# Attention heads 3 to 7: scores over 64 rows, position as a bias of the exponential

### What does this kernel compute?

```python
def alibi_slopes(n_heads):
    return 2.0 ** (-8.0 * jnp.arange(1, n_heads + 1, dtype=jnp.float32) / n_heads)
...
        dist = qpos[:, None] - key_pos[None, :]
        causal = dist >= 0
        bias = -slopes[:, None, None] * dist.astype(f32)
        s = jnp.einsum('bhmqd,bhmkd->bhmqk', qb, k) + bias[None, :, None]
        s = jnp.where(causal, s, -jnp.inf)
        p = jax.nn.softmax(s, axis=-1)
        a = p[:, :, 0] - lam_full * p[:, :, 1]
        return jnp.einsum('bhqk,bhkd->bhqd', a, vf)
...
    o = head_rms(o) * (1.0 - lam_init)
```

### What does the change do?

In heads 3 to 7 (HAUG = 3) the score matmuls contract only the 64 rows of the map, map 0 on partitions 0 to 63 and map 1 on 64 to 127. The position becomes a bias for each key inside the exponential, which GpSimd computes into `kb` ahead of each head; it is taken relative to a position of the query block, and what depends on the query alone cancels in the softmax. The mask of whole tiles becomes `Vo`, a copy of the odd V tiles scaled by 0 or 1 (with the ones column), which the last key tile of each query tile uses in place of V. VectorE writes `Vo` in a second pass over each block of V. The position loads for heads 3 to 7 are dropped. Heads 0 to 2 stay as they were.

```diff
@@ -548,11 +548,15 @@
     ms = AA.take([128, 4], F32)
     rs4 = AA.take([128, 4], F32)
     abf = AA.take([128, 4, 128], BF16)
+    Vo = AA.take([128, NPAIR, 130], BF16)
+    kb = [AA.take([128, 4, NT], F32) for _ in range(2)]
 
     kaug_ld = sig('kaug_ld')
     qaug_ld = [sig('qaug_ld%d' % m) for m in range(4)]
     wd_ld = [[sig('wd_ld%d%d' % (s, j)) for j in range(3)] for s in range(2)]
     t_one = sig('t_one')
+    t_vo = sig('t_vo')
+    t_kb = sig('t_kb')
     t_pj = sig('t_pj')
     t_kv = sig('t_kv')
     t_s = sig('t_s')
@@ -566,11 +570,13 @@
     t_at = sig('t_at')
     BLK = ['k0', 'v0', 'q0', 'k1', 'v1', 'q1', 'k2', 'v2', 'k3', 'v3', 'q2', 'k4', 'v4', 'k5', 'v5', 'q3', 'k6', 'v6', 'k7', 'v7']
     MEND = (8, 24, 48, 80)
+    HAUG = 3
     FIRST = 54
     UPF = 7
 
     def kv(h, b):
-        return 32 * h + sum(1 if x[0] == 'v' else 2 for x in BLK[:b + 1])
+
+        return 32 * h + 8 * max(0, h - HAUG) + sum(1 if x[0] == 'v' and h < HAUG else 2 for x in BLK[:b + 1])
 
     def kvn(h, name):
         return kv(h, BLK.index(name))
@@ -697,6 +703,9 @@
             if h:
                 e.wait_ge(t_av.h, 80 * (h - 1) + 52 + 4 * c)
             t_kv.on(e.tensor_copy(out=Vg[:, 4 * c:4 * c + 4, 0:128], in_=bk.rearrange("p (j d) -> p j d", j=4)))
+            if h >= HAUG:
+                t_kv.on(e.tensor_scalar(out=Vo[:, 2 * c:2 * c + 2, 0:128], in0=bk.rearrange("p (j d) -> p j d", j=4)[:, 1:4:2, :],
+                                        scalar1=fe, scalar2=None, op0=ALU.mult))
         elif kind == 'k':
             if h:
                 e.wait_ge(t_s.h, 80 * (h - 1) + 52 + 4 * c)
@@ -1016,20 +1025,35 @@
             t_cm.on(e.affine_select(out=blk, in_=blk, pattern=[[0, 2], [1, 128]], compare_op=ALU.is_ge, fill=0.0, base=0,
                                     channel_multiplier=-1))
 
+        def key_bias(h):
+            sl = 2.0 ** -(h + 1)
+            if h >= 2:
+                e.wait_ge(t_e.h, 80 * (h - 1))
+            for m in range(4):
+                t_kb.on(e.tensor_scalar(out=kb[h % 2][:, m, :], in0=pp[:, PP_KPOS:PP_KPOS + NT], scalar1=pp[:, PP_Q512 + m:PP_Q512 + m + 1],
+                                        scalar2=sl, op0=ALU.subtract, op1=ALU.mult))
+
         for h in range(8):
+            if h == 1:
+                e.wait_ge(m_t.h, 64)
+                e.wait_ge(m_o[0].h, 16 * 32)
+                e.wait_ge(m_o[1].h, 16 * 32)
+                t_vo.on(e.tensor_copy(out=Vo[:, :, 128:129], in_=fe.unsqueeze(1).broadcast_to([128, NPAIR, 1])))
             if 0 < h < 7:
                 e.wait_ge(t_pj.h, 20 * h)
             if h < 7:
                 load_wd(e, h + 1)
+            if HAUG <= h + 1 < 8:
+                key_bias(h + 1)
             for m in range(4):
                 for i in range(8 * m, 8 * m + 8, 2):
                     mask(80 * h + MEND[m] - 8 + i - 8 * m)
-                if h < 7:
+                if h + 1 < HAUG:
                     e.wait_ge(t_s.h, 80 * h + MEND[m])
                     load_qaug(e, h + 1, m)
-                elif m == 0:
+                elif h == 7 and m == 0:
                     load_wm(e, 0, range(3))
-                elif m == 2:
+                elif h == 7 and m == 2:
                     load_wm(e, 0, (3,))
 
     def attn_pe(e):
@@ -1038,13 +1062,16 @@
             c0 = col0(m, i)
             if i == 0:
                 e.wait_ge(t_kv.h, kvn(h, 'q%d' % m))
-                e.wait_ge(qaug_ld[m].h, 32 * (h + 1))
+                if h < HAUG:
+                    e.wait_ge(qaug_ld[m].h, 32 * (h + 1))
             if i % 4 == 0 and i // 8 == m:
                 e.wait_ge(t_kv.h, kvn(h, 'k%d' % (i // 4)))
             if T >= 2:
                 e.wait_ge(t_e.h, T - 1)
             for a in range(2):
                 KTx, QTx = (KTb, QTb) if a else (KTa, QTa)
+                if h >= HAUG:
+                    KTx, QTx = KTx[64 * a:64 * a + 64], QTx[64 * a:64 * a + 64]
                 bk = bank(2 * (T % 2) + a)
                 ins = e.matmul(bk[:, c0:512], lhsT=KTx[:, i * 128:(i + 1) * 128], rhs=QTx[:, m * 512 + c0:(m + 1) * 512],
                                start=True, stop=True)
@@ -1059,16 +1086,19 @@
             if T == 0:
                 e.wait_ge(t_kv.h, kv(0, UPF - 1))
                 e.wait_ge(t_one.h, 1)
+            if T == 80 * HAUG:
+                e.wait_ge(t_vo.h, 1)
             if i == 0 and hm:
                 e.wait_ge(t_oc.h, 3 * hm - 1)
             e.wait_ge(t_e.h, T + 1)
             dg = masked(T)
             u0 = c0 // 128 + (1 if dg else 0)
             for u in range(u0, 4):
+                vals = Vo[:, i // 2, 0:129] if h >= HAUG and i == 8 * m + 2 * u + 1 else Vg[:, i, 0:129]
                 for a in range(2):
                     if i == 0 and hm and u == 3 and a == 0:
                         e.wait_ge(t_oc.h, 3 * hm)
-                    ins = e.matmul(oreg(a, u), lhsT=Pb[T % 3][:, a, u * 128:(u + 1) * 128], rhs=Vg[:, i, 0:129],
+                    ins = e.matmul(oreg(a, u), lhsT=Pb[T % 3][:, a, u * 128:(u + 1) * 128], rhs=vals,
                                    start=(i == 0 and (u == u0 or (u == 3 and a == 0))), stop=(i == 8 * m + 2 * u + 1),
                                    skip_group_check=True)
             if not dg:
@@ -1114,8 +1144,14 @@
             e.wait_ge(t_s.h, T + 1)
             if T >= 3:
                 e.wait_ge(t_av.h, T - 2)
-            t_e.on(e.activation(out=Pb[T % 3][:, :, c0:512], in_=psum[:, 2 * (T % 2):2 * (T % 2) + 2, c0:512],
-                                func=AF.Exp, scale=0.125))
+            if h >= HAUG:
+                if m == 0 and i == 0:
+                    e.wait_ge(t_kb.h, 4 * (h - HAUG + 1))
+                t_e.on(e.activation(out=Pb[T % 3][:, :, c0:512], in_=psum[:, 2 * (T % 2):2 * (T % 2) + 2, c0:512],
+                                    func=AF.Exp, scale=0.125, bias=kb[h % 2][:, m, i:i + 1]))
+            else:
+                t_e.on(e.activation(out=Pb[T % 3][:, :, c0:512], in_=psum[:, 2 * (T % 2):2 * (T % 2) + 2, c0:512],
+                                    func=AF.Exp, scale=0.125))
             hm = closing_at(T, 8)
             if hm is not None:
                 closing(hm)
@@ -1287,7 +1323,7 @@
                     if it < 4 and j == 2:
                         e.wait_ge(t_at.h, 16 * (29 + m))
                     if it == 1 and j == 3:
-                        e.wait_ge(t_kv.h, 256)
+                        e.wait_ge(t_kv.h, kv(7, 19))
                     for kc in range(8):
                         if j < 2:
                             rhs = hT[:, kc, 8 * m:8 * m + 7:2, 4:132]
```

### Where does the old version spend its time?

One profiled execution on the slowest core, in us unless ns is written; L12 is line 12 of the kernel. 1 busy time (PEld: TensorE's weight loads), 2 busy tenths in 40 slices (PEclk: granted clock), 3 DMA queues, 4 the chain that ended last, 5 costly groups with the idle time before them and its releaser, 6 DMA issues.

```text
span 1927.8 us, 43482 instructions; the slowest of 8 cores (1918.4 to 1927.8 us)
## 1 busy us (share of the span) xinstructions
PE 1838.3 (95%) x14818; PEld 1153.1 (60%) x14818; DVE 849.4 (44%) x1614; ACT 1008.9 (52%) x1631; POOL 503.0 (26%) x861
## 2 busy tenths in 40 slices
PE   4699999999999999999999999999999999999998
PEld 3578778867666766667676766444444444444443
DVE  5867767754444444444535353222235040312216
ACT  5677667657677767677776767211134203021134
POOL 2246656630101111111011010222211505142240
PEclk9799999999999999999999999999999999999999
DMA  9721531210101010101000010322178512222004
GB/s 251 209 33 34 84 59 30 49 34 8 21 7 24 7 21 10 21 10 21 10 14 18 5 26 10 69 44 43 24 173 177 97 35 44 44 45 44 1 14 162
DMA packets 103523, 97.96 MB, mean 51 GB/s; under 512 B 74936, under 2 KB 75704, under 8 KB 103184
## 3 DMA queue, kind: packets, MB, share of 16 engines
q0 software_dynamic: 22528, 41.74, 13.1%
q1 hardware_dynamic: 80784, 53.44, 10.5%
HBM read 111.97 MB, written 8.39 MB: 62 GB/s over the span
## 4 chain that ended last, share of the span: by engine, by line
PE 88%; DVE 5%; issue 3%; DMA 2%; ACT 1%; SPq 0%; POOL 0%; DVEq 0%; ACTq 0%; POOLq 0%
PE psum L1298 12%; PE psum L1455 11%; PE psum L1443 11%; PE psum L1049 11%; PE psum L1071 11%; PE psum L676 6%; PE psum L673 5%; PE psum L795 5%; PE psum L482 4%; PE psum L1369 3%; PE psum L678 3%; PE psum L812 2%; DMA big<-big 1%; DMA big<-xl 1%; DVE big L517 1%
## 5 line engine op out<-in xcount | busy, mean ns | idle before, releaser
L1117 ACT ACTIVATE big<-psum 128x1024 bf16<-128x1024 f32 (+3 forms) x640 | 561.9, 895 | 217.7 <-PE psum L1049 138.4
L1049 PE MATMUL psum<-big 128*128 128x512 bf16 (+3 forms) x1280 | 339.8, 347 | 2.9 <-ACT big L1117 2.8
L1071 PE MATMUL psum<-big 128*128 128x129 bf16 x4096 | 332.4, 220 | 0.0
L1071 PEld LDWEIGHTS psum<-big 128*128 128x128 bf16 x4096 | 274.9, 98 | 89.1 <-issue 0.6
L1466 ACT ACTIVATE big<-psum 128x512 f32<-128x512 f32 x128 | 76.4, 597 | 308.6 <-PE psum L1443 305.7
L1016 POOL TENSOR_SCALAR_AFFINE_SELECT big<-big 128x256 bf16<-128x256 bf16 x128 | 55.6, 435 | 695.3 <-ACT big L1117 695.3
L1492 DVE TENSOR_TENSOR big<-psum,big 128x512 f32<-128x512 f32 x128 | 88.4, 690 | 335.0 <-PE psum L1455 335.0
L1298 PE MATMUL psum<-big 128*128 128x512 bf16 x1024 | 222.1, 379 | 0.0
L1443 PE MATMUL psum<-big 128*128 128x512 bf16 x1024 | 221.7, 379 | 0.0
L1455 PE MATMUL psum<-big 128*128 128x512 bf16 x1024 | 221.7, 379 | 0.0
L1418 POOL TENSOR_TENSOR big<-big 128x512 bf16<-128x512 f32 x128 | 133.5, 1043 | 194.4 <-ACT big L1466 194.4
(11 more groups left out here) (141 smaller groups left out, 2181.7 us busy)
## 6 DMA issues: line engine op xcount, KB each, us to landing
big<-xl SPq DMA_DIRECT2D x48, 512.0 KB, 9.2
big<-w POOLq DMA_DIRECT2D x8, 2048.0 KB, 15.5
big<-w_blk POOLq DMA_DIRECT2D x48, 256.0 KB, 4.8
out<-big SPq DMA_DIRECT2D x16, 512.0 KB, 2.7
big<-w_vo POOLq DMA_DIRECT2D x8, 512.0 KB, 11.1
big<-w_am POOLq DMA_DIRECT2D x16, 256.0 KB, 6.3
big<-big SPq DMA_TRANSPOSE x172, 2.4
big<-vb SPq DMA_DIRECT2D x5, 512.0 KB, 8.7
```

Of the source, the lines that this page charges most:

```text
L1049: ins = e.matmul(bk[:, c0:512], lhsT=KTx[:, i * 128:(i + 1) * 128], rhs=QTx[:, m * 512 + c0:(m + 1) * 512], start=True, stop=True)
L1071: ins = e.matmul(oreg(a, u), lhsT=Pb[T % 3][:, a, u * 128:(u + 1) * 128], rhs=Vg[:, i, 0:129], start=(i == 0 and (u == u0 or (u == 3 and a ...
L1117: t_e.on(e.activation(out=Pb[T % 3][:, :, c0:512], in_=psum[:, 2 * (T % 2):2 * (T % 2) + 2, c0:512], func=AF.Exp, scale=0.125))
```

### How long did it take before?

| | |
|---|---|
| time, median of 3 runs | 1928.59 us |
| lowest run | 1925.06 us |
| profiled execution, its own time | 1928.85 us |
| its span, slowest core (core 3) | 1927.8 us |
| spans of the 8 cores | 1918.4 to 1927.8 us |
| TensorE busy | 1838.3 us (95%) |
| ScalarE busy | 1008.9 us (52%) |
| VectorE busy | 849.4 us (44%) |
| GpSimd busy | 503.0 us (26%) |
| granted TensorE clock, mean of a core | 0.990 to 0.993 |
| score matmuls, first and last start | 403.6 and 1200.4 us |

### Did it help?

Slower: a run takes 1.2% more time than it did.

The changed kernel takes 1950.12 us, median of 9 runs (lowest 1948.1), against 1929.33 us for the kernel before, timed beside it. The ratio is 1.0125, with a 95% interval of 1.0095 to 1.0155, where 1873 us were forecast. It is a ratio of means, which one execution of 1967.5 us draws up; by the two medians the change costs 1.1%. The profiled execution spans 1948.7 us on its slowest core.

The account below looks back on a forecast made before the run. TensorE was taken to bound attention. Side-by-side score matmuls save 75 us, less 10 for ScalarE coming close, 5 for the second V pass and 5 for drain: 55 us, so about 1873 us, 1855 to 1935 in 8 of 10 cases.

Parts of the forecast that it names:

- TensorE bounds the stretch: Attention, 403 to 1200 us: TensorE is the bound, busy 95.9 of each 100 us, against ScalarE 71 and VectorE 47.
- The two maps' matmuls run side by side, worth 75 us: Score matmuls, heads 3 to 7: pairs on separate partitions and banks overlap, saving 14.9 us a head, 75 over five.
- Some drain at two changes of layout a tile, 5 us in all: Row-layout changes, two a tile in 400 tiles: some drain is likely, priced by no row; 5 us taken off.
- the strongest way to the other side: Row layouts can't follow each other in the pipeline: exposed ends up to 0.16 us cost 128 us, kernel about 1980 us.
- ScalarE comes close, 10 us: Full tiles: TensorE's 1.10 us nears the exponential's 1.02, so TensorE waits now and then; 10 us taken off.
- The second pass over V, 5 us: VectorE's extra pass over half of each V block, beside casts that projection already waits for: another 5 us off.
- Key-bias operations and the dropped loads are off the path: Heads 3 to 7: four key-bias operations a head are small, dropped position loads were off the path; no time counted.

### Why was the prediction wrong?

The kernel became slower, 1950.1 us against 1929.3, where 1873 was forecast, in a range of 1855 to 1935. In heads 3 to 7, where all of it lies, the time grew by 19 to 21 us: 12 to 14 from the second pass of VectorE over V, 5.6 from the row change of the score matmuls and 1.8 from the bias. The gain of 72 us that should have stood against this was eaten within the row change itself.

That is the main cause of the missing gain, and of the miss of some 77 us it makes up about 74: the pair of score matmuls does run side by side, but every change between matmuls over 128 rows and over 64 rows leaves TensorE unused for about 0.1 us, and a tile has two. Going in, the step from the last product to the first score matmul grew from 57 to 152 ns; coming out, a step of 216 ns became 319 after 512 columns, and the narrower ones grew by the same 103. That is 0.198 us a tile and 79 us over the 400 tiles of heads 3 to 7. Running side by side cut the step within the pair from 216 to 3 ns at 512 columns, and from 162, 109 and 56 at the narrower ones: by a head's 56, 8, 8 and 8 pairs 72 us over five heads. With the row change alone (no bias, no second pass) the kernel took 1937.4 us against 1928.8, and those heads took 5.6 us longer. With everything else of the change kept and the score matmuls put back on 128 rows, the steps were again 57, 216 and 216 ns. With both matmuls put on the same 64 rows, so that they can't overlap, the step within the pair was 226 ns and the edges stayed at 152 and 308 ns: the price is that of changing rows. What stands behind the 0.1 us was not taken apart. The trace shows that at both edges the weight load starts with its matmul (into the pair both at 961.96 us, out of it both at 962.28), where that of the first score matmul used to start 55 ns ahead, and that such a load lasts 93 ns over 64 rows and 98 ns over 128, close to the 95 and 103 ns lost. A load that can't start early would fit this; whether it is the reason, no run shows.

The Trainium skill, "TensorEngine Tiling (Array Packing)", section "Key Properties", says that changing the tiling mode, and not just the tile, drains TensorE. The trace shows a loss at each such change, 95 ns in and 103 ns out, which fits a drain but doesn't tell it from a late weight load. The Trainium skill, "TensorE: Matmul & The Clock Gate", section "Measured speedup vs the span model", gives about 4 ns of span for each further tile of a pack; here it is 3 ns.

Step by step:

- *TensorE bounds the stretch.* Right, before and after: it is busy 95.9 and 95.6 of 100 us, and taking the bias out of the exponential changed the stretch by 1.5 us only.
- *The two maps' matmuls run side by side, worth 75 us.* Right: 72 us by the steps.
- *Some drain at two changes of layout a tile, 5 us in all.* This is the step that failed: 79 us, 0.198 us a tile. The forecast said itself that no row priced it, and that an exposed end could be up to 0.16 us; it named that mechanism as the strongest way to the other side, and then its sum took a sixteenth of what was measured. With an edge between 0 and 0.16 us the middle is 64 us, and the sum with it comes out near no change.
- *ScalarE comes close, 10 us.* Not put to the test: the term was for tiles that had become shorter, and they did not, so ScalarE waited as before, and without the bias the stretch was only 1.5 us shorter. One of its inputs was wrong: the forecast took the exponential of a full tile at its old 1.02 us, and with a bias for each partition it takes 1.11, more than the 1.10 us that it gave TensorE for such a tile.
- *The second pass over V, 5 us.* Right in kind, too small: with it taken out of the changed kernel the stretch took 503.5 us instead of 515.4 to 517.4, so 12 to 14 us. TensorE's waits for VectorE, from 720 to 1200 us, fell from 23.6 to 16.2 us. Another part came by way of the clock: with the pass the granted clock fell to 0.50 for 3.4 us three or four times on each core, at such a wait, without the pass once or twice. Cores of the same kernel with one drop more have a stretch longer by about 1.5 us (517.1 to 517.4 with four, 515.4 to 515.8 with three).
- *Key-bias operations and the dropped loads are off the path.* Nothing in the traces speaks against it; it wasn't tried by itself.

The sum, from the runs, for the stretch of heads 3 to 7: the row change 5.6 us, the bias on top of it 1.8 (501.7 to 503.5 us), the second pass 12 to 14, together the 19 to 21 us by which it grew from 496.1. The larger part of the measured slowdown is thus VectorE's second pass, with the clock behind it; but that there is a slowdown at all and not a gain is the change of rows. Without its edges the 72 us, less some 15 for bias and pass, would be about 3% of the time. This is an estimate and an upper one, since tiles that much shorter would have brought ScalarE's 1.11 us to the fore; no run shows it.

### What carries over to other kernels?

A single pair of matmuls over half the rows, run side by side between matmuls over all rows, does not pay here. It earned 0.213 us at 512 columns and 0.053 at 128, and was fenced in by two edges of 0.1 us each: at 512 columns that is nearly even (0.213 against 0.198), and below it a loss. Count the changes between row layouts beforehand and price each; with several pairs between two edges the sum should turn, but that was not tried. When a step has a bound and no row, work the sum at the middle of the bound before setting the likeliest case. And an operation added to an engine that is idle half the time (VectorE, 47 of 100 us) still costs where it stands in line ahead of what the bounding engine waits for: look for those places in the waits, one by one, and at the granted clock after each.

### What did the runs show of the hardware that was not expected?

- A change between 128-row and 64-row matmuls costs 95 ns going in and 103 coming out when the pair runs side by side. With both matmuls on the same rows it costs 95 and 92, and the step within the pair is 10 ns over that of two 128-row matmuls (226 against 216).
- Two score matmuls on the two halves of the rows start 3 ns apart and both finish in the 0.39 us of one.
- An exponential with a bias for each partition takes 87 to 90 ns more at every width (1112 against 1023 ns, 901 against 811, 684 against 597, 473 against 384). The Trainium skill, "ScalarE: Activation LUTs", section "What ACT_TABLE_LOAD costs", says that each per-partition pointer operand of an activation adds about 93 ns; the trace agrees.
- The length of a wait does not settle whether the clock falls to 0.50 at it. At the change to the second query block, with the scores of heads 3 to 7 on 128 rows, a wait of 1.87 us was never followed by a drop (kernel before), and one of 2.18 us in one head of five on each core (scores put back, second pass kept). With the scores on 64 rows the drop came in three or four heads of five at 2.0 us, in one or two at 1.62 us (no second pass), and in up to five at 1.38 us (both matmuls on the same rows), on one core of that kernel in none. What else decides was not taken apart.
